# Waits moved into ring-slot branches, and the hidden transposes moved ahead of the gate and up product

## The edit

The two hidden transposes come first in the branch, and the gate and up product follows in one piece. The wait for the product's input (`a_xe`, in layer 0) and both waits ahead of the down product stand inside the branches. The wait for `v_gu` ahead of the product is gone, since the wait for `v_hid`, now ahead of the whole product, comes after it in VectorE's order. In layer 1 the wait for `v_ix` stands ahead of the branches. The sums b + 1 and b + 2 are put in registers once in each turn, and a semaphore increment (`pe_go`) is added.

```diff
                     e, slot, step = experts_of(word)
-                    pe.wait_ge(a_xe, b + 2)
                     if last:
+                        pe.wait_ge(a_xe, b + 2)
                         pick_and_gather(b + 3)
-                    pe.wait_ge(v_gu, b + 1)
+                        pe.wait_ge(v_ix, b + 3)
+                    turned, freed = pe.snap(b + 2), pe.snap(b + 1)
 
                     def up_and_turn(ks):
+                        if not last:
+                            pe.wait_ge(a_xe, turned)
+                        pe.wait_ge(v_hid, freed)
+                        pe.sem_inc(pe_go, 1)
+                        turn_hidden()
                         up_landed(e, ks)
-                        up(ks, range(0, 2), False)
-                        pe.wait_ge(v_hid, b + 1)
-                        if last:
-                            pe.wait_ge(v_ix, b + 3)
-                        up(ks, range(2, 3), False)
-                        turn_hidden()
-                        up(ks, range(3, 4), True)
+                        up(ks, range(4), True)
...
-                    pe.wait_ge(a_h, b + 1)
-                    pe.wait_ge(a_y, b + 2)
 
                     def down_now(ks):
+                        pe.wait_ge(a_y, turned)
+                        pe.wait_ge(a_h, freed)
                         down_landed(now, ks)
                         down(ks)
```

## What the kernel has to compute

```python
def run_block(args):
    tok, wt, e = args
    xb = h[tok]
    hid = jax.nn.silu(xb @ w_gate[e]) * (xb @ w_up[e])
    return (hid @ w_down[e]) * wt[:, None]

y = lax.map(run_block, (slot_tok, slot_w, block_e))
return jax.ops.segment_sum(y.reshape(n_slots, d), slot_tok, num_segments=n_tok)
```

## The kernel as it stood

| what | value |
|---|---|
| measured time, median of 3 (lowest, highest) | 1939.07 us (1934.5, 1941.07) |
| profiled execution | span 1948.2 us |
| TensorE busy | 1745.0 us (90%) |
| gate and up matmuls, L1369 | 4160 records, 505.2 us |
| down matmuls, L1394 | 2048 records, 251.3 us |
| copies of the transposed hidden rows, L1001 (one for each block) | 128 |
| result scatters, L741 (one for each block of layer 0) | 80 |
| HBM traffic | 288 GB/s over the span |

### One profiled run, no edit

One profiled execution on the slowest core, in us unless ns is written; L12 is line 12 of the kernel. 1 busy time (PEld: TensorE's weight loads), 2 busy tenths in 40 slices (PEclk: granted clock), 3 DMA queues, 4 the chain that ended last, 5 costly groups with the idle time before them and its releaser, 6 DMA issues. The chain is left out here.

```text
span 1948.2 us, 40678 instructions
## 1 busy us (share of the span) xinstructions
PE 1745.0 (90%) x12455; PEld 740.2 (38%) x12456; DVE 855.8 (44%) x2899; ACT 600.2 (31%) x1239; POOL 246.5 (13%) x254
## 2 busy tenths in 40 slices
PE   5999789878989999989997689969799999999997
PEld 4545554432323333333332355545433333333332
DVE  2255673444544544545554625664422323222233
ACT  2142372222333333333333204234122222222222
POOL 0002300002222222222221000230000000000000
PEclk9999799999999999999998879979899999999999
DMA  9314710557999999999964863471599999999980
GB/s 339 104 65 159 274 68 1 195 222 282 402 413 413 396 382 385 399 411 361 370 250 170 327 205 108 162 272 36 213 361 413 390 374 414 414 413 415 412 325 22
DMA packets 155441, 552.02 MB, mean 283 GB/s; under 512 B 21000, under 2 KB 25836, under 8 KB 138488
## 3 DMA queue, kind: packets, MB, share of 16 engines
q1 hardware_dynamic: 132704, 507.10, 66.5%
q0 software_dynamic: 15984, 42.18, 5.7%
q10 hardware_dynamic: 6696, 1.98, 0.4%
HBM read 536.11 MB, written 24.25 MB: 288 GB/s over the span
## 5 line engine op out<-in xcount | busy, mean ns | idle before, releaser
L1369 PE MATMUL bank<-arena 128*32 128x512 f32 x4160 | 505.2, 604 | 20.7 <-issue 12.3
L1394 PE MATMUL bank<-arena 128*32 128x512 f32 x2048 | 251.3, 603 | 35.3 <-issue 34.5
L1369 PEld LDWEIGHTS bank<-arena 128*32 128x32 f32 x4160 | 112.6, 110 | 231.0 <-issue 218.8
L1914 DVE COPY arena<-arena 128x12 bf16 (+1 forms) x270 | 53.1, 197 | 255.9 <-issue 255.9
L1001 ACT ACTIVATE arena<-bank 128x128 f32<-128x128 f32 x128 | 35.5, 278 | 392.2 <-PE bank L1435 371.8
L1969 DVE TENSOR_TENSOR arena<-arena,bank 64x512 f32<-64x512 f32 x130 | 88.5, 681 | 150.2 <-ACT arena L979 148.2
L1010 ACT ACTIVATE arena<-bank 128x512 f32<-128x512 f32 x128 | 76.5, 597 | 230.0 <-PE bank L1394 230.0
L1104 PE MATMUL bank<-arena 128*128 128x512 f32 (+3 forms) x384 | 133.0, 506 | 3.2 <-DVE arena L1590 2.9
L741 POOL DMA_INDIRECT yrows<-arena x80 | 81.3, 1017 | 414.1 <-ACT arena L1010 414.1
L1394 PEld LDWEIGHTS bank<-arena 128*32 128x32 f32 x2048 | 57.4, 109 | 161.2 <-issue 158.0
L1359 PEld LDWEIGHTS bank<-arena 128*128 128x128 f32 x528 | 74.1, 210 | 110.6 <-issue 109.4
(11 more groups left out here) (337 smaller groups left out, 2000.5 us busy)
## 6 DMA issues: line engine op xcount, KB each, us to landing
arena<-in_exp_w_gate SPq DMA_DIRECT2D x128, 1024.0 KB
arena<-in_exp_w_up SPq DMA_DIRECT2D x128, 1024.0 KB
arena<-in_exp_w_down SPq DMA_DIRECT2D x128, 1024.0 KB
arena<-in_w_ada SPq DMA_DIRECT2D x10, 3072.0 KB, 12.4
arena<-in_w_ada SPq DMA_DIRECT2D x8, 2048.0 KB, 14.3
arena<-in_w_in SPq DMA_DIRECT2D x8, 2048.0 KB, 9.1
arena<-yrows SPq DMA_DIRECT2D x16, 1024.0 KB, 18.2
arena<-in_w_out SPq DMA_DIRECT2D x4, 2048.0 KB, 9.7
```

The lines of the kernel that those rows point to most:

```text
L1369: ins = pe.matmul(bank[0][r:r + UNIT, :], XGT[:, c, hh, un, :], wv[un][:, :, hh, c, :], start=(c == 0), stop=(c == 3))
L1394: ins = pe.matmul(bank[2][r:r + UNIT, :], HIDT[:, c, UNIT * un:UNIT * un + UNIT], wv[un][:, c, cg * 512:(cg + 1) * 512], start=(c == 0), s ...
```

## Timing with the edit

New time over old: 1.004, so close to no change.

The kernel after takes 1947.67 us (median of 7 runs, 1944.38 to 1951.12), the kernel before 1939.07 us (median of 7, 1934.5 to 1942.83). The ratio is 1.004, with a 95% interval of 1.0028 to 1.0052: slower by 8.6 us, where 11 us less had been forecast.

A forecast was written before the change was run, and what follows sets the result against it. TensorE was taken to set the pace, with the DMA close behind in layer 0. Of 17 us at most, 6 us in layer 1 and half of 10 us in layer 0 gave about 11 us less: 1928 us, range 1917 to 1943 us.

The forecast's parts named there:

- One group switch fewer saves 0.13 us for each block: Gate and up product, 128 blocks: 32 records in one piece take 3.57 us in place of 3.70 us, 17 us at most.
- All of it shows in layer 1, 6 us: Experts of layer 1, where TensorE is busy for all of the window: the whole saving should show, 6 us.
- The waits that move were nearly all met already, so their place matters little: Waits moved into branches: resolving the branch ahead of them gives little; fewer register sums pay for the added increment.
- Half of the saving shows in layer 0, 5 us: Layer 0: of 10 us saved, half is kept, since the DMA is near its ceiling and some waits are for issue.
- The hidden rows are ready in time, with a wider margin in layer 1: Start of the product: in layer 0 the hidden rows end with 0.49 us left; in layer 1 the margin is wider.
- The rival: Layer 0 product behind the hidden rows: 0.35 us lost in each of 80 blocks, 28 us; chance of slower 0.17.

## Review

### Why the prediction was wrong: a wait ahead of the branches holds the branches back

The prediction was 1928 us, 11 us less than before; measured were 1947.67 us, 8.6 us more (ratio 1.004, interval 1.0028 to 1.0052).

**The main cause.** In layer 1 TensorE now waits for `v_ix` (VectorE has written the slot rows) ahead of the branches over ring slots. The wait is met some 0.6 to 0.7 us after the index matmuls end, and only then does the sequencer go through the branches. The gather matmuls that run meanwhile cover about 1.1 us from the write on; in over half of the blocks the first transpose comes later than that, up to 1.62 us after the write (median of all blocks 1.31 us), and TensorE stands still for up to 0.6 us. Before, this wait stood in the middle of the product, behind the branches and 16 matmul records. With this one wait moved ahead of the branches in the kernel before, and nothing else, the kernel took 1954.7 us against 1938.46 us, and a block of layer 1 10.939 us in place of 10.637 us. With the wait put inside the branch and the rest of the change kept, the kernel took 1938.22 us against 1939.25 us, and a block 10.527 us.

The blocks with long gaps are the same ones when the change is made in layer 1 alone (distances within 0.1 us of those of the whole change), so the gap belongs to the block and not to chance. That it follows the branch path which the block takes is likely, but the trace does not show the paths. The Trainium skill, page "Advanced Engine Details and Errata", section "Control Flow Timing", gives about 108 ns for a compare-and-branch and 51 ns for an unconditional one. An estimate from that page: the last slot needs two more comparisons than the first, some 0.2 us. In the trace the longest time from the write to the first transpose is 1.62 us and the shortest 0.98 us, and in the shortest the gather may hide a part, so the measured spread is at least 0.64 us, about three times the estimate. What else is in it was not measured.

**Step by step.**

- *One group switch fewer saves 0.13 us for each block.* Right. With the wait put inside the branch, where no gap stands ahead of the transposes, the block of layer 1 takes 10.50 us in place of 10.635 us. The shortest block of layer 0 that has no gap takes 6.70 us in place of 6.84 us. (Blocks that follow one with a gap read 0.03 us less, 10.47 and 6.67 us, since the distance is counted from a late start.)
- *All of it shows in layer 1, 6 us.* Wrong, and the step that failed. 0.13 us for 46 blocks is 6 us gained, as forecast; the gap, which the sum put at nothing, costs 10.739 - 10.50 = 0.24 us for each, 11 us; net 4.7 us lost. Layer 1 as a whole got 10.0 us longer (516.2 to 526.2 us); the rest lies at its start, see below.
- *The waits that move were nearly all met already, so their place matters little.* Wrong for the one wait that was moved outward. The prediction priced only waits that move into branches, and took its margins from when TensorE's array is free, not from when its sequencer must start on the branches.
- *Half of the saving shows in layer 0, 5 us.* Too large. Layer 0 took 616.4 to 617.3 us in three profiles with the new code and 618.1 and 618.6 us in two with the old (628.0 us in the profile of the kernel before, an execution longer than any timed one): 1 to 2 us. With the change there alone the kernel took 1940.86 us against 1939.25 us, no difference. With 50 MB less to load in layer 0 the new order was worth 8.0 us (1938.67 to 1930.64 us), so the load on the DMA decides whether the saving shows, as the prediction had it. How it does so stays open: in those five profiles the products waited for weights 13.8 to 16.7 us in all, no longer with the new code than with the old, while the idle time ahead of the down product, which ends on nothing that the profile shows, was 25 to 28 us with the new code and 16 us with the old (33.5 us in the profile of the kernel before).
- *The hidden rows are ready in time, with a wider margin in layer 1.* Right. The transposes start 1.13 us after them in the block of layer 0 shown and 4.21 us after them in that of layer 1.
- *The rival: in layer 0 the transposes wait for the hidden rows and 28 us are lost, about 1950 us.* It did not happen: the shortest blocks of layer 0 got shorter. That its 1950 us lie close to the measured 1947.67 us is luck; the loss came in the other layer and from another wait.

**What is left.** Without the gap the change still brings nothing: 1938.22 us against 1939.25 us, where 11 us less had been forecast. A part of that lies between the first product of layer 1 and its second block, which took 22.2 us in the profile before, 27.6 us after (5.4 of the 10.0 us of layer 1; 1.65 us are the first block's own gap ahead of the transposes, absent with the wait put inside the branch), 25.2 us with the wait put inside the branch, and 25.6 us with layer 1 as before and the change in layer 0 alone. There the first product of the loop stops between two matmuls with no wait between them. The timeline of the kernel after, and of the kernel with the change in layer 0 alone:

```profile
1408.43 0.42 PE L1435 MATMUL bank<-arena 64*128 64x64 f32 x2 [1.65 <-issue]
1408.78 0.62 PE L1369 MATMUL bank<-arena 128*32 128x512 f32 x1
1413.33 5.10 PE L1369 MATMUL bank<-arena 128*32 128x512 f32 x31 [3.94 <-issue]
```
```profile
1408.05 1.06 PE L1369 MATMUL bank<-arena 128*32 128x512 f32 x6
1413.23 5.28 PE L1369 MATMUL bank<-arena 128*32 128x512 f32 x18 [4.12 <-issue]
```

The stop of about 4 us is there with the old code of layer 1 too, and it stays with the wait put inside the branch (3.88 us); the profile before has a stop of 2.22 us. The DMA of the kernel after, in the window of the stop (1409.4 to 1413.3 us), has one transfer of 16 KB on the queue that the profile calls "instruction":

```profile
q8 instruction: 1, 0.02, 1.7%
```

It runs from 1410.75 to 1411.80 us, and the matmuls go on at 1413.33 us, 1.5 us after it. In all eight kernels profiled the stop in this product ends 1.3 to 1.5 us after such a transfer. The Trainium skill, page "Runtime: NRT & Kernel Launch", section "Instruction fetch mechanics", says that a branch to a page of code that is not loaded stalls until a DMA has fetched it. The trace agrees in that a transfer of instructions precedes the end of each stop, though the stops stand 3 to 27 records behind the branch and not at it. So the stops look like waits for code. No run changed the size or the place of the code, and why the transfer comes later in one kernel than in another stays open.

### What to carry to other kernels

A wait that stands ahead of a run-time branch delays the branch as well: count the time from its semaphore to the first instruction behind the branches (up to 1.62 us here, of which other matmuls covered 1.1 us), not the time until the engine is free. Where a wait is met late, put it inside the branch, and put ahead of the branch only what was met long before. And where both TensorE and the DMA are near full, what one saves shows only as far as the other has room, so price the two for each stage.

### What the runs showed of the hardware that was not expected

- The time from a met wait through the branches to the first matmul differs from block to block, up to 1.62 us, in few distinct values (1.17, 1.22, 1.31, 1.35, 1.43, 1.48 and 1.61 us come up again and again), and the same block has nearly the same gap in two kernels.
- A product of 32 records stopped for 1.2 to 4.1 us in the first block of layer 1 with no wait in that place, in each kernel profiled, and went on 1.3 to 1.5 us after a 16 KB transfer of the instruction queue.
- After a wait of 3.35 us for weights the granted clock was at the lower of its two levels (1.2 and 2.4 GHz), and the next product took 6.22 us in place of 3.64 us. So a wait for the DMA costs more than its own length.
